# Attention scores transposed one slot head later in the program text, a fourth staging buffer for the input, and a constant awaited at its first reader

## The edit

Three things. The transposition of the attention weights for query block d-1, until now emitted at the end of down slot d, is emitted at the head of slot d+1, ahead of the scores of the next block. The ring of staging buffers has four buffers instead of three, and the pieces are asked for in other portions: four at the start of the step, two in up slot 1 and two in up slot 2, where it was three, then two, two and one in slots 1 to 3. ScalarE's wait for `colt` moves from the head of its program to its first use in a norm. Besides, in step 0, the load of mixer weight tile 10 is emitted at the end of down slot 7 instead of slot 8.

```diff
--- before.py
+++ after.py
@@ -352,6 +352,8 @@
             self.norm_rs(mp[0], "F")
         if mp and d == 15:
             self.norm_hn_all(mp[0], "F")
+        if mp and 2 <= d < 6:
+            self.turn(mp[0], d - 2)
         if mp and 1 <= d < 5:
             self.scores(mp[0], d - 1)
         if mp and 3 <= d < 7:
@@ -391,8 +393,6 @@
         if d == 3:
             self.pool_in(main, 1)
             self.m_store(s, 7)
-        if 1 <= d < 5:
-            self.turn(main, d - 1)
         if d == 2:
             self.value_ln(main, 0)
             self.value_ln(main, 1)
@@ -433,12 +433,15 @@
                 self.pool_in(mp[1], 1)
                 self.value_rs(mp[1])
                 self.value_ln(mp[1], 0)
+        if d == 7 and s == 0:
+            self.m_load(s, 10)
         if d == 8:
             if both:
                 self.attend(mp[1], 0)
                 self.pool_mean(mp[1], 1)
                 self.pool_out(mp[1], 0)
-                self.m_load(s, 10)
+                if s:
+                    self.m_load(s, 10)
             self.m_store(s, 8)
             if s == 0:
                 for t in range(3):
@@ -836,9 +839,6 @@
 
 
 class ScalarE(Engine):
-    def setup(self):
-        self.e.wait_ge(*self.s.ld_const.at("colt"))
-
     def act(self, out, in_, func, **kw):
         return self.e.activation(out=out, in_=in_, func=func, **kw)
 
@@ -894,6 +894,8 @@
     def norm_rs(self, p, kind):
         e, s, n = self.e, self.s, p.n
         b = self.ps("norm", kind, *p.id)
+        if p.i == 0 and p.x == 0 and kind == "M":
+            e.wait_ge(*s.ld_const.at("colt"))
         e.wait_ge(*s.pe_norm.at(kind, *p.id, 3))
         self.act(b[:, 0:n], b[:, 0:n], AF.Ln, bias=self.m["colt"][:, C_EPS:C_EPS + 1], scale=1.0 / D).then_inc(*s.act_norm.inc("ln", kind, *p.id))
         e.wait_ge(*s.act_norm.at("ln", kind, *p.id))
@@ -1718,7 +1720,7 @@
         return self.parts[i][x]
 
     def io_pieces(self, j):
-        return range(0, 3) if j == 0 else range(2 * j + 1, min(2 * j + 3, 8))
+        return range(0, 4) if j == 0 else range(2 * j + 2, min(2 * j + 4, 8))
 
     def stage(self, p, tb, half):
         if p.sm:
@@ -1901,7 +1903,7 @@
             "hcon": pair("hcon", (128, 2, NJ, 2), (128, 2, NJ, 2)),
             "wM": ring("wsM", 3, (128, 2048), BF16),
             "wF": ring("wsF", 4, (128, 2048), BF16),
-            "io": ring("io", 3, (128, 512)),
+            "io": ring("io", 4, (128, 512)),
             "tabc": sb("tabc", (128, U)),
             "tabs": sb("tabs", (128, U)),
             "sq": ring("sq", 2, (128, U), BF16),
@@ -1965,7 +1967,7 @@
         s.pool_mix, s.pool_ffn, s.pool_norm, s.pool_fin = (signal(n) for n in ("poolmix", "poolffn", "poolnorm", "poolfin"))
         s.mcast, s.mload, s.mstore = many("mcast", 3), many("mload", 3), many("mstore", 3)
         s.fcast, s.fload, s.fstore = many("fcast", 4), many("fload", 4), many("fstore", 4)
-        s.ld_io, s.ld_tab, s.st_y, s.st_stg = many("ldio", 3), many("ldtab", 2), many("sty", 2), many("ststg", 2)
+        s.ld_io, s.ld_tab, s.st_y, s.st_stg = many("ldio", 4), many("ldtab", 2), many("sty", 2), many("ststg", 2)
         s.st_gv = signal("stgv", 16)
         s.ld_const, s.ld_cast, s.ld_x0 = Each(signal, "ldconst"), Each(signal, "ldcast"), Each(signal, "ldx")
```

## The computation

```python
def trunk_layer(x, lp, pos0, past):
    z = rmsnorm(x, lp['g_mix']) @ lp['w_in']              # (B, T, 2048)
    q, k, v, c_b, c_c, c_h, g_u, g_v, p_in = jnp.split(z, split_points(), axis=-1)
    ...
    o_attn = window_attention_prompt(q, k, v, lp['sink']) # or _sample, with the cache
    ...
    x = x + jnp.concatenate([o_attn, o_conv, o_gmlp, o_pool], axis=-1) @ lp['w_out']
    up = rmsnorm(x, lp['g_ffn']) @ lp['w_up']             # (B, T, 2 * 2816)
    up, ffn_state = causal_dwconv(up, ffn_past, lp['ffn_conv_w'])
    gate, val = jnp.split(up, 2, axis=-1)
    return x + (jax.nn.silu(gate) * val) @ lp['w_down'], states
# D_MODEL 1024, two layers, x_prompt (16, 2048, 1024), x_sample (8, 32, 1024); then a final rmsnorm
```

## Where the time went without the edit

| what | us |
|---|---|
| time, median of 3 (range) | 3159.98 (3158.09 to 3162.28) |
| the profiled execution, its own time | 3168.97 |
| its span on the slowest core (core 0) | 3167.4 |
| spans of the 8 cores | 3141.1 to 3167.4 |
| TensorE matmuls busy | 2875.1 (91%) |
| VectorE / ScalarE / GpSimd busy | 1875.3 / 1624.9 / 1458.3 |

### Its profile

How to read it: one execution, slowest core, us unless ns; L and a number is a source line. 1 busy time by engine, 2 the same in 40 slices (tenths; PEclk the granted TensorE clock), 3 DMA queues, 4 the chain that set the end, 5 groups by cost and what they waited for, 6 DMA issues and landing times.

```text
span 3167.4 us, 57854 instructions; the slowest of 8 cores (3141.1 to 3167.4 us)
## 1 busy us (share of the span) xinstructions
PE 2875.1 (91%) x15590; PEld 1353.0 (43%) x15590; DVE 1875.3 (59%) x4137; ACT 1624.9 (51%) x3403; POOL 1458.3 (46%) x1649
## 2 busy tenths in 40 slices
PE   4678988889899999999999999999999999999997
PEld 2234434344444444444444444444444444444443
DVE  3358366387384765757574665747466575747562
ACT  1455364275364755545464654536375553636462
POOL 1246354275263644445363544536264443626362
PEclk9789999999999999999999999999999999999998
DMA  7379755597744534354554635444453634444353
GB/s 174 61 174 215 151 177 124 142 204 185 204 151 125 189 119 158 126 155 129 159 161 122 185 128 152 134 140 143 125 178 120 194 133 143 138 135 140 111 171 108
DMA packets 157022, 474.03 MB, mean 150 GB/s; under 512 B 17880, under 2 KB 20390, under 8 KB 156582
## 3 DMA queue, kind: packets, MB, share of 16 engines
q1 hardware_dynamic: 141990, 422.74, 41.9%
q0 software_dynamic: 14720, 47.59, 9.9%
HBM read 452.71 MB, written 65.12 MB: 163 GB/s over the span
## 4 chain that ended last, share of the span: by engine, by line
PE 65%; issue 9%; DVE 8%; ACT 7%; DMA 7%; POOL 3%; SPq 1%; DVEq 0%; ACTq 0%; POOLq 0%
PE psb L801 26%; PE psb L825 15%; PE psb L640 9%; PE psb L782 7%; ACT Pn L843 2%; DMA io<-x_p 2%; POOL sq L1419 1%; PE psb L677 1%; ACT L843 1%; DMA im_d<-wsF 1%; DMA wsM<-wm 1%; DVE cc L1377 1%; ACT cc L843 1%; POOL act L1419 1%; DMA wsF<-wu 1%
## 5 line engine op out<-in xcount | busy, mean ns | idle before, releaser
L801 PE MATMUL psb<-hnF,wsF 128*128 128x512 bf16 x5376 | 1221.4, 383 | 15.9 <-DVE fhalo L1383 6.8
L801 PEld LDWEIGHTS psb<-hnF,wsF 128*128 128x128 bf16 x5376 | 520.1, 98 | 652.5 <-issue 64.8
L843 ACT ACTIVATE cc<-psb,coltS 128x512 f32<-128x512 f32 x704 | 477.9, 689 | 563.5 <-PE psb L801 446.6
L825 PE MATMUL psb<-act,wsF 128*128 128x512 bf16 x2816 | 671.6, 390 | 15.5 <-DMA wsF<-wd 10.1
L1419 POOL TENSOR_TENSOR cc<-cc,ct 128x511 f32<-128x511 f32 x352 | 447.6, 1272 | 214.1 <-DVE fhalo L1383 134.1
L1419 POOL TENSOR_TENSOR act<-cc 128x512 bf16<-128x512 f32 x352 | 464.0, 1320 | 0.1
L825 PEld LDWEIGHTS psb<-act,wsF 128*128 128x128 bf16 x2816 | 274.3, 100 | 349.2 <-issue 54.7
L640 PE MATMUL psb<-hnM,wsM 128*128 128x512 bf16 x1624 | 383.7, 382 | 3.9 <-DVE hnM L1135 2.4
L1373 DVE SCALAR_TENSOR_TENSOR cc<-psb,coltS,cc 128x511 f32<-128x511 f32 x352 | 262.3, 745 | 210.6 <-ACT cc L843 210.5
L1377 DVE SCALAR_TENSOR_TENSOR cc<-psb,coltS,cc 128x510 f32<-128x510 f32 x352 | 261.2, 742 | 55.3 <-ACT ct L843 53.7
L1375 DVE SCALAR_TENSOR_TENSOR cc<-psb,coltS,cc 128x510 f32<-128x510 f32 x352 | 263.3, 748 | 37.7 <-DVE cc L1373 1.4
(11 more groups left out here) (222 smaller groups left out, 3153.8 us busy)
## 6 DMA issues: line engine op xcount, KB each, us to landing
wsF<-im_u SPq DMA_DIRECT2D x308, 512.0 KB, 4.1
wsM<-im_m SPq DMA_DIRECT2D x168, 512.0 KB, 4.1
wsF<-im_d SPq DMA_DIRECT2D x224, 352.0 KB, 3.0
wsF<-wu POOLq DMA_DIRECT2D x44, 512.0 KB, 8.8
im_u<-wsF SPq DMA_DIRECT2D x44, 512.0 KB, 8.3
y_p<-scr SPq DMA_DIRECT2D x64, 256.0 KB, 2.6
io<-x_p SPq DMA_DIRECT2D x56, 256.0 KB, 6.6
wsF<-wd POOLq DMA_DIRECT2D x32, 352.0 KB, 6.9
```

The source lines that it names most:

```text
L801: ins = e.matmul(b[:, p.sm * h * 256:p.sm * h * 256 + n], lhsT=wt[:, o:o + 128], rhs=p.hnF[:, k, 0:n], start=k == 0, stop=k == 7)
L825: ins = e.matmul(b[:, 0:n], lhsT=wt[:, k * 128:(k + 1) * 128], rhs=p.act[:, half * HK + k, 0:n], start=half == 0 and k == 0, stop=half == ...
L843: return self.e.activation(out=out, in_=in_, func=func, **kw)
```

## Expected

The prediction took TensorE to bound the kernel's body, its matmuls busy 91% of the span, so only waits could be won. 3160 - 18 - 4 = 3138 us, with 2 us given back: 3140 us, range 3124 to 3157.

## On the chip

New time over old: 0.9932, so faster.

The kernel with the change takes 3140.65 us, the kernel before 3159.64 in the same comparison (medians of four runs each). In some runs here, those of the kernel before included, the cores of one die have a lower granted clock and the time is longer (one run with the change: 0.86 against 0.97, 3406.75 us; three runs of the experiment with four buffers and the old portions: about 0.95 against 0.97, 3175.6 to 3197.7 us), and the ratios leave out the longest of these. The ratio is 0.9932, 95% interval 0.9913 to 0.9952, that is 21 us less, where the two medians differ by 19. The profiled execution took 3143.1 us.

What follows compares the result with a forecast made beforehand.

Steps and rivals of the forecast that it cites:

- The moved transposition and the moved weight load change nothing: Attention transposition between down slots and load of weight tile 10 on GpSimd: no instruction between old and new place, no effect.
- The ring removes 18 us: Input staging, seven tiles: a bit over half of TensorE's 33.1 us of waits for input pieces is removable, 18 us.
- The fourth buffer lets pieces 3 to 7 be asked for a slot earlier: Input staging: pieces asked for about one slot earlier, hiding waits in up slots 2 to 4; nothing for the first pair.
- The head gains 4 of the 12 us: Program start: without ScalarE's wait for constants, TensorE's transposes end some 10 us earlier, the first norm only 4 us.
- 2 us go back to competing weight transfers: Allowance against the gains: 2 us given back to weight transfers that compete, making the forecast 3140 us instead of 3138.
- The rival: First tile's casts delay state load and first weights; four-piece portion delays weight loads in seven tiles: 3168 us, slower 0.08.

## Looking back

### Why the prediction was right

The change made the kernel 21 us faster (ratio 0.9932, 0.9913 to 0.9952), 3140.65 us, and the forecast was 3140. The main cause is that SyncE asks for the pieces of the input earlier (each 128 tokens x 512 features, brought by DMA into the ring of staging buffers, then transposed by TensorE), so that TensorE no longer waits for them: its wait for pieces fell from 28.8 to 6.3 us per core (mean of the eight), and the seven steps that load a tile became 19.2 us shorter in sum, the head of the program (all ahead of the first up matmul) 2.9 us, all other stages together 0.0. With the ring of four buffers and its new portions alone the kernel took 0.9946 of the time before (0.9930 to 0.9961); with the four buffers alone and the pieces asked for at the old places it gained nothing. That the forecast came within 1 us is luck: three runs with the change lie between 3134.3 and 3143.1 us, and its terms miss by one to two us each, in both directions.

Term by term:

- *The moved transposition and the moved weight load change nothing.* Right: the engines run their instructions in the same order in both traces, and the two other parts alone add up to the whole (22.8 us of mean span against 22.1). A move in the program's text counts only where an engine has another instruction between the old and the new place.
- *The ring removes 18 us, a bit over half of the 33.1 us of waits on the slowest core.* The size was right, 19.2 us by the stages and 17 us by the time with this part alone; the working was not, and its errors offset each other. 33.1 us was one core's figure; the mean core waited 28.8, and about four fifths of that went, 22.5 us. Some of it came back, which the forecast did not have: in the steps that load a tile TensorE's waits for VectorE and GpSimd grew from 19.8 to 24.0 us. The estimate leaned on one tile, around 854 us, where the first pair cost 6.86 us and the last piece 0.30. That tile is the exception: it is the only one where the first pair costs several us, and there it still waits (6.55 us).
- *The fourth buffer lets pieces 3 to 7 be asked for a slot earlier* (a slot is one of the portions of a step; the eight pieces 0 to 7 of a tile are transposed in pairs, a pair per slot). This step was incomplete. Only pieces 3, 5 and 7 go out earlier; 4 and 6 already stood two slots ahead of their use. And the buffer does not move them: with four buffers and the pieces asked for in the old portions the kernel gained nothing (ratio 1.0034, 1.0003 to 1.0065, with four of seven runs at 3159.0 to 3161.3 us, within the 3155.7 to 3165.7 of the kernel before; wait for pieces 25.5 us). SyncE works through its list in order, and in the old list pieces 3, 5 and 7 stand one slot ahead of their use: TensorE was ready for them 3.8, 5.0 and 5.2 us after their issue, where a piece took a median of 6.6 us to land on the slowest core. The new portions put them two slots ahead, TensorE comes to them after 13.3, 8.8 and 8.3 us, and its idle time before them fell from 23.0 to 0.6 us. By the program's text the buffer is what makes the earlier place usable, since with three the fourth piece would have to wait for the first to be transposed, and all behind it in SyncE's list with it; three buffers with the new portions were not run. The page "DMA: Bandwidth & Descriptors" of the Trainium skill, section "Rules for kernel authors", says to issue a DMA early, compute, and wait on its semaphore late; these traces agree (wait for pieces 28.8 us before, 6.3 after), and add that "early" is set by the issuing engine's list and not by the free buffer alone.
- *The head gains 4 of the 12 us that TensorE's transposes stood behind ScalarE.* Right in mechanism, 2.9 us in size (3.1 with the constants' wait moved alone). The first tile's copies end 13.5 us earlier, but the next things that the first norm needs, the sample's input and the cached keys, come by loads issued behind the constants: the cached state lands at 27.2 us before and 27.7 after (means of the cores), and ScalarE's copy of the keys moved from 29.6 to 28.8 us only. The first norm's logarithm still comes 2.9 us earlier. Before, GpSimd issued its weight loads right ahead of its squares for the norm, and now it issues them long before: from the copy of the keys to the logarithm it was 10.1 us, and is 8.0, with the constants' wait moved alone too. With the state loads put ahead of the constants the copy came at 25.8 us, but the constants then took 14.6 us to land instead of 8.4 (core 0), and of the 3 us won 2.1 reached the first up matmul. The page "DMA: Bandwidth & Descriptors" of the Trainium skill, section "Queues, rings and completion order", says that each DMA engine goes round its queues packet by packet; a state load of 256 KB that takes about as long with three weight casts in GpSimd's queue as with seven (13.0 and 13.9 us) fits that, but no run here isolates it.
- *2 us go back to competing weight transfers.* Not shown. In the steps that load a tile TensorE's waits for weights are 8.0 us per core before and 8.6 after, over the whole span 45.1 and 47.3, where runs with one part of the change have 44.1 to 46.4; a difference of 2 us is within that. What did come back came as waits for VectorE and GpSimd.
- *The rival: four weight casts, released earlier, delay the state load and the first weights by as much, and the portion of four pieces delays the weight load behind it in each tile.* It did not come true. The casts went out at 14.4 us instead of 28.0 and each took longer to land (22.6 us instead of 13.3, means of the cores), but the state load took only 0.9 us longer, the head is shorter by 2.9 us, and in the steps that load a tile the waits for weights grew by 0.6.

### What to carry to other kernels

Before adding a buffer to a ring, look at where the load is issued: compare, piece by piece, the time from the issue until the reader is ready with the time to landing, and move the issue in the queue engine's list as well; here a fourth buffer with the issue left in the later slot gained nothing. When a wait is taken away at the start of a program, count only up to the next load that the same chain needs; here 2.9 of 13.5 us arrived. When a wait is taken away in the body, look for what comes back as another; here 19.2 of 22.5 us arrived. And compare traces by stage over all cores when the slowest core changes.

### What was not expected of the hardware

Swapping the order of two loads on one queue while the DMA engines were 80% busy or more moved the time from one to the other: the state load went from 14.1 to 10.5 us and the constants from 8.4 to 14.6 (core 0). With four more weight casts in GpSimd's queue at the same time, on the other hand, the state load took only 0.9 us longer (13.0 before, 13.9 after, means of the cores). A fourth buffer with the old portions, 256 KB more of staging, left the wait for pieces at 25.5 us against 28.8.
